# One-hot distances of the first half on TensorE, copies of the spread that walk the keys outside, later up loads and two rows moved

## What was changed

TensorE computes the distances of the first half's one-hot rows, both lists of four tokens in four matmuls of 512 columns (number by identity, plus identity by minus iota), into PSUM banks 0 and 1; ScalarE takes Abs from there in one or two instructions in place of seven. VectorE makes one weighted row in every second step, where it made one in each. The copies out of the spread's PSUM banks iterate over keys outside and tokens inside (runs of four in `W`), where they went over tokens outside. The up chunks are asked for once the last ring row has landed (before: the first once the row numbers were there, the next after the first half's dot products). `PRE` goes from 4 to 2: two more late slots are taken beside the up chunks, whose late additions start two chunks later. The split of chunk 0 (`u_high(0)` on ScalarE, `u_low(0)` on VectorE) moves from the end of the first half's spread to the middle and to the end of the pairs. One late ring row is taken before and one after the second half's weights, and two steps' key rows of the pairs are made before those weights are there. The transposed numbers of the second half go through PSUM bank 4 instead of 0, two steps earlier. Left out of the diff: four semaphores of the attention stage become one, and new semaphores are declared.

```diff
@@
 SPREAD_G = SLOTS // GS
-NUM1_AT = 16
+NUM1_AT = 14
+XRES_AT = 20
 PE_SLOTS = tuple(range(9, 118, 3))
@@
 TOPK_PARTS.update({(2 + j // 3, j % 3): 2 + j * 14 // 18 for j in range(18)})
-DVE_ROWS = 1
+DVE_EVERY = 2
 LATE_AT = (10, 74, 18, 82, 0)
...
 IDLE = 3
-PRE = 4
-LATE_ADD = 69
+PRE = 2
+LATE_ADD = 71
 QUARTER = D // 4
@@
         key12 = at("key12", [P, 2, SLOTS], 5)
+        key_r = at("key_r", [P, 2, SLOTS], 8, F32R)
+        iota_neg = at("iota_neg", [P, NKEYS], 7, F32R)
+        ident_r = at("ident_r", [P, P], 7.5, F32R)
         eidf = at("eidf", [P, SLOTS], 6)
@@
+        def dve_row(b):
+
+            return b % DVE_EVERY == DVE_EVERY - 1
+
+        def dve_rows(n):
+
+            return sum(dve_row(b) for b in range(n))
+
         def late_after(j):
@@
             sp.wait_ge(eidx_done, 8)
+            sp.wait_ge(down_used, SLOTS - len(PE_SLOTS))
+            sp.wait_ge(diag_done, len(PE_SLOTS))
+            sp.wait_ge(down_in[down_slot[-1]], 16 * down_turn[-1])
             for i in range(NKEYS):
-                if i == 1:
-                    sp.wait_ge(down_used, SLOTS - len(PE_SLOTS))
                 if i == 3:
@@
                 pe.wait_ge(num_done, 2)
-                pe.wait_ge(numT_done, 1)
+                pe.wait_ge(topk_read, 5)
                 for a in range(2):
                     for l in range(2):
-                        ins = mm(psum[a * PAIRS:(a + 1) * PAIRS, 0, l * P:(l + 1) * P], key12[:, l, 0:DENSE[1]], ident,
+                        ins = mm(psum[a * PAIRS:(a + 1) * PAIRS, 4, l * P:(l + 1) * P], key12[:, l, 0:DENSE[1]], ident,
                                  start=True, stop=True)
@@
+            def distances(b):
+
+                if b >= 1:
+                    pe.wait_ge(dist_done, b)
+                for l in range(2):
+                    o = psum[:, l, :]
+                    mm(o, key_r[:, 1 - l, :], ident_r[:, BT * b:BT * b + BT].unsqueeze(2).to_broadcast([P, BT, NKEYS]),
+                       start=True, stop=False)
+                    ins = mm(o, ident_r[:], iota_neg[:].unsqueeze(1).to_broadcast([P, BT, NKEYS]), start=False, stop=True)
+                ins.then_inc(dist_ps, 1)
+
             def spread(b):
-                pe.wait_ge(oh_ready, b + 1)
+                if dve_row(b):
+                    pe.wait_ge(oh_ready, dve_rows(b + 1))
                 pe.wait_ge(oh2_ready, b + 1)
@@
                     mm(psum[:, bank, 0:P], W[:, 1, 0, :], W[:, 1, 0, :], start=True, stop=True)
-                pe.wait_ge(oh_ready, NB + b + 1)
+                pe.wait_ge(oh_ready, dve_rows(NB) + b + 1)
                 for q in range(BT):
@@
             pe.wait_ge(diag_done, len(PE_SLOTS))
+            pe.wait_ge(wT_done, 1)
+            pe.wait_ge(iota_done, 1)
+            distances(0)
+            distances(1)
             for b in range(NB):
...
                     numbers_T_twice()
-                    pe.wait_ge(topk_read, 5)
+                if b == XRES_AT:
+                    pe.wait_ge(numT_done, 2)
                     for c in range(4):
...
                 spread(b)
+                if b + 2 < NB:
+                    distances(b + 2)
             weights_T_twice()
@@
                 act.wait_ge(num_ps, 1)
+                nc.scalar.copy(key_r[:], key12[:])
                 nc.scalar.copy(numT[:, 0].rearrange("p l t -> p (l t)"), psum[:, 0, 0:2 * P]).then_inc(numT_done, 1)
@@
                     ins = nc.scalar.copy(numT[rows_, 1, :, 0:PAIRS],
-                                         psum[rows_, 0, 0:2 * P].rearrange("p (l t) -> p l t", l=2)[:, :, rows_])
+                                         psum[rows_, 4, 0:2 * P].rearrange("p (l t) -> p l t", l=2)[:, :, rows_])
                 ins.then_inc(numT_done, 1)
@@
-            dists = [0]
-
             def one_hots_0(b):
-                par = b % 2
+                par, q0 = b % 2, int(dve_row(b))
                 if b >= 2:
                     act.wait_ge(W_ps, b - 1)
-                for q in range(BT):
-                    for l in range(2):
-                        if l == 0 or q >= DVE_ROWS:
-                            A(oh[:, l, par, q, :], iota128[:], ACT.Abs, bias=numT[:, 0, 1 - l, BT * b + q:BT * b + q + 1],
-                              scale=-1.0).then_inc(dist_done, 1)
-                            dists[0] += 1
-                act.wait_ge(dist_done, dists[0])
-                A(oh[:, 0, par], oh[:, 0, par], ACT.Relu, bias=1.0, scale=-1.0)
-                A(oh[:, 1, par, DVE_ROWS:], oh[:, 1, par, DVE_ROWS:], ACT.Relu, bias=1.0, scale=-1.0).then_inc(rows_done, 1)
+                act.wait_ge(dist_ps, b + 1)
+                both = oh[:, :, par].rearrange("p l q k -> p l (q k)")
+                if q0 == 0:
+                    A(both, psum[:, 0:2, :], ACT.Abs).then_inc(dist_done, 1)
+                    act.wait_ge(dist_done, b + 1)
+                    A(both, both, ACT.Relu, bias=1.0, scale=-1.0).then_inc(rows_done, 1)
+                else:
+                    cs = slice(q0 * NKEYS, BT * NKEYS)
+                    A(both[:, 0], psum[:, 0, :], ACT.Abs)
+                    A(both[:, 1, cs], psum[:, 1, cs], ACT.Abs).then_inc(dist_done, 1)
+                    act.wait_ge(dist_done, b + 1)
+                    A(both[:, 0], both[:, 0], ACT.Relu, bias=1.0, scale=-1.0)
+                    A(both[:, 1, cs], both[:, 1, cs], ACT.Relu, bias=1.0, scale=-1.0).then_inc(rows_done, 1)
                 act.wait_ge(rows_done, b + 1)
-                for q in range(DVE_ROWS, BT):
+                for q in range(q0, BT):
                     ins = A(oh[:, 1, par, q, :], oh[:, 1, par, q, :], ACT.Copy, scale=wT[:, BT * b + q:BT * b + q + 1])
...
                 act.wait_ge(W_ps, b + 1)
-                nc.scalar.copy(W[:, 1, :, BT * b:BT * b + BT].rearrange("p i t -> p t i"),
-                               psum[:, 2 + b % 2, :].rearrange("p (t i) -> p t i", i=NKEYS)).then_inc(W_out, 1)
+                nc.scalar.copy(W[:, 1, :, BT * b:BT * b + BT],
+                               psum[:, 2 + b % 2, :].rearrange("p (t i) -> p i t", i=NKEYS)).then_inc(W_out, 1)
...
                     t = a * PAIRS + BT * b
-                    ins = nc.scalar.copy(W[:, 0, :, t:t + BT].rearrange("p i t -> p t i"),
-                                         psum[:, bank + a, :].rearrange("p (t i) -> p t i", i=NKEYS))
+                    ins = nc.scalar.copy(W[:, 0, :, t:t + BT], psum[:, bank + a, :].rearrange("p (t i) -> p i t", i=NKEYS))
                 ins.then_inc(W_out, 1)
@@
                     numbers_out_pairs()
-                if b == NB - 6:
-                    act.wait_ge(eidx_done, HALVES * PEER_H // 2)
-                    u_high(0)
@@
                 spread_pairs_out(b)
+                if b == NB1 // 2:
+                    u_high(0)
             act.wait_ge(W_out, NB + NB1)
@@
                 if half == 1 and h0 == 0:
-                    dve.wait_ge(num_ps, 1)
+                    dve.wait_ge(numT_done, 1)
                 seq(ts(pab[:, 0, hs], pos[:, half, hs], 4, None, ALU.logical_shift_right))
@@
                 gelu_inner(a, g1, g2)
-                for j in range(PRE if half else 0):
-                    pre_dot(j)
+                if half == 1:
+                    pre_dot(0)
                 gelu_outer(half + 1, a, gw[half].rearrange("p h s -> p (h s)")[:, 0:DENSE[half]], g1, g2, w_done)
...
+                if not dve_row(b):
+                    return
                 if b >= 2:
                     dve.wait_ge(W_ps, b - 1)
-                for q in range(DVE_ROWS):
+                t = BT * b
+                ts(oh[:, 1, b % 2, 0, :], iota128[:], numT[:, 0, 0, t:t + 1], wT[:, t:t + 1],
+                   ALU.is_equal, ALU.mult).then_inc(oh_ready, 1)
+
+            def rows_pairs(b):
+
+                dve.wait_ge(W_ps, NB + b - 1)
+                n2 = numT[:, 1, 1, BT * b:BT * b + BT].unsqueeze(2).to_broadcast([P, BT, NKEYS])
+                tt(oh[:, 0, b % 2], iota128[:].unsqueeze(1).to_broadcast([P, BT, NKEYS]), n2, ALU.is_equal)
+
+            def weighted_pairs(b):
+
+                for q in range(BT):
                     t = BT * b + q
-                    ins = ts(oh[:, 1, b % 2, q, :], iota128[:], numT[:, 0, 0, t:t + 1], wT[:, t:t + 1],
-                             ALU.is_equal, ALU.mult)
-                ins.then_inc(oh_ready, 1)
-
-            def one_hots_pairs(b):
-
-                par, p0 = b % 2, BT * b
-                dve.wait_ge(W_ps, NB + b - 1)
-                n2 = numT[:, 1, 1, p0:p0 + BT].unsqueeze(2).to_broadcast([P, BT, NKEYS])
-                tt(oh[:, 0, par], iota128[:].unsqueeze(1).to_broadcast([P, BT, NKEYS]), n2, ALU.is_equal)
-                for q in range(BT):
-                    ins = ts(oh[:, 1, par, q, :], iota128[:], numT[:, 1, 0, p0 + q:p0 + q + 1], wT[:, p0 + q:p0 + q + 1],
+                    ins = ts(oh[:, 1, b % 2, q, :], iota128[:], numT[:, 1, 0, t:t + 1], wT[:, t:t + 1],
                              ALU.is_equal, ALU.mult)
@@
```

(37 more changed lines are left out.)

## The program it belongs to

```python
def peer(x, w_query, sub_keys_1, sub_keys_2, expert_down, expert_up):
    ...
    v1, i1 = lax.top_k(s1, PEER_TOPK)
    v2, i2 = lax.top_k(s2, PEER_TOPK)
    ...
    top_s, pos = lax.top_k(cand, PEER_TOPK)
    eidx = jnp.take_along_axis(cand_idx, pos, axis=-1)
    g = jax.nn.softmax(top_s, axis=-1)

    def chunk(args):
        xi, ei, gi = args
        u = expert_down[ei]                     # one row of 2048 per token and choice
        a = jax.nn.gelu(jnp.einsum('cd,ced->ce', xi, u)).astype(jnp.float32)
        w = (a * gi).astype(xi.dtype)
        return jnp.einsum('ce,ced->cd', w, expert_up[ei])
```

## Baseline

| what | before |
|---|---|
| median of 3 runs | 2085.68 us (2084.84 to 2085.79) |
| profiled execution | 2085.77 us; its span 2084.0 us |
| busy share of the span | TensorE 90%, VectorE 74%, ScalarE 43%, GpSimd 38% |
| moved by DMA | 620.13 MB, mean 298 GB/s |
| GB/s in 1200 to 1250 us, in 1500 to 1700 us | 427, 396 |
| granted TensorE clock in 1250 to 1306 us, in 1500 to 1700 us | 0.50, 1.00 |
| one dot product of VectorE, by the chain of waits | 2.21 us |
| one step of ScalarE in the first half's spread, by the chain of waits | 4.98 us (from 1239.12 to 1244.10) |
| of it: copy of W 0.95, seven distances 1.95, relu 0.63 + 0.42, three weighted rows 0.98 | us |
| one pairs step of the second half, by the chain of waits | TensorE 2.05 us, ScalarE 1.96 us |
| start of the first up chunk on TensorE | 1372.10 us |

### Its profile

The page is one execution under the profiler, slowest core; times in us unless marked ns, Lnnn a source line. Parts: engine busy times, 40 slices in busy tenths (PEclk is TensorE's granted clock), DMA queues, the critical chain, the costliest instruction groups (busy, mean ns, idle before and its releaser), DMA issues.

```text
span 2084.0 us, 28489 instructions
## 1 busy us (share of the span) xinstructions
PE 1867.4 (90%) x11459; PEld 1654.0 (79%) x11459; DVE 1542.0 (74%) x1872; ACT 902.7 (43%) x1283; POOL 796.2 (38%) x494
## 2 busy tenths in 40 slices
PE   8999999999999999788886344599999999999997
PEld 7989977999998799678885233478888888888886
DVE  5444446333455578999999988856788888999998
ACT  4333346334334432223231899653434444343443
POOL 1310300000000023655566777123454444777782
PEclk9999999999999999899998555699999999999999
DMA  7855530555566446999999999258999999999996
GB/s 256 292 202 171 174 121 22 182 181 182 183 221 241 162 156 227 420 426 426 426 417 395 427 427 398 112 184 309 381 400 410 386 387 381 373 395 404 400 390 253
DMA packets 142669, 620.13 MB, mean 298 GB/s; under 512 B 9680, under 2 KB 20192, under 8 KB 84464
## 3 DMA queue, kind: packets, MB, share of 16 engines
q0 software_dynamic: 46352, 336.11, 39.8%
q1 hardware_dynamic: 93712, 280.05, 36.9%
q10 hardware_dynamic: 2512, 2.75, 0.4%
HBM read 616.77 MB, written 2.10 MB: 297 GB/s over the span
## 4 chain that ended last, share of the span: by engine, by line
PE 68%; DVE 15%; ACT 9%; issue 5%; POOL 2%; DMA 2%; DVEq 0%; SPq 0%; ACTq 0%
PE psum L625 67%; DVE down_rows L2057 6%; ACT oh L1567 3%; ACT oh L1575 1%; ACT W L1580 1%; POOL c_lo L1211 1%; ACT oh L1571 1%; DMA down_rows<-in_peer_expert_down_dram,eidx 1%; DVE w_lo L1715 1%; POOL late_rows L1177 1%; ACT W L1588 1%; DMA u_raw<-in_peer_expert_up_dram 1%; ACT oh L1572 1%; DVE onehot L2017 0%; DVE onehot L2020 0%
## 5 line engine op out<-in xcount | busy, mean ns | idle before, releaser
L1715 DVE TENSOR_TENSOR w_lo<-raw,w_hi 128x2048 fp32r<-128x2048 f32 x124 | 291.4, 2350 | 349.1 <-ACT w_hi L1275 349.1
L1275 ACT CAST w_hi<-raw 128x2048 fp32r<-128x2048 f32 x124 | 236.2, 1904 | 415.5 <-PE psum L625 415.5
L625 PE MATMUL psum<-u_hi,c_hi 128*128 128x512 f32 x1024 | 399.5, 390 | 5.5 <-POOL c_lo L1211 4.6
L625 PE MATMUL psum<-u_lo,c_hi 128*128 128x512 f32 x1024 | 398.5, 389 | 0.0
L625 PE MATMUL psum<-u_hi,c_lo 128*128 128x512 f32 x1024 | 398.5, 389 | 0.0
L2161 DVE TENSOR_TENSOR u_lo<-u_raw,u_hi 128x2048 fp32r<-128x2048 f32 x128 | 303.6, 2372 | 98.3 <-ACT u_hi L1623 96.6
L2057 DVE CUSTOM_DVE_ANT_0 down_rows<-down_rows,xn 128x2048 f32<-128x2048 f32 x159 | 358.6, 2286 | 5.0 <-DMA down_rows<-in_peer_expert_down_dram,eidx 4.3
L1177 POOL DMA_INDIRECT down_rows<-in_peer_expert_down_dram,eidx x159 | 281.7, 1772 | 147.4 <-issue 44.0
L625 PE MATMUL psum<-act_hi,w_hi 128*128 128x256 f32 x1088 | 310.2, 285 | 4.4 <-DVE w_lo L1715 4.4
L625 PE MATMUL psum<-act_lo,w_hi 128*128 128x256 f32 x1088 | 308.7, 284 | 0.0
L625 PE MATMUL psum<-act_hi,w_lo 128*128 128x256 f32 x1088 | 308.6, 284 | 0.0
(11 more groups left out here) (302 smaller groups left out, 3093.4 us busy)
## 6 DMA issues: line engine op xcount, KB each, us to landing
u_raw<-in_peer_expert_up_dram SPq DMA_DIRECT2D x128, 1024.0 KB, 6.8
raw<-in_w_in_dram SPq DMA_DIRECT2D x76, 1024.0 KB, 5.0
raw<-in_w_out_dram SPq DMA_DIRECT2D x16, 1024.0 KB, 5.0
raw<-in_peer_w_query_dram SPq DMA_DIRECT2D x16, 1024.0 KB, 5.0
raw<-in_w_up_nsa_dram SPq DMA_DIRECT2D x8, 1024.0 KB, 4.9
raw<-in_w_up_fox_dram SPq DMA_DIRECT2D x8, 1024.0 KB, 5.0
cmp_w<-in_k_cmp_w_dram SPq DMA_DIRECT2D x4, 1024.0 KB, 10.7
cmp_w<-in_v_cmp_w_dram SPq DMA_DIRECT2D x4, 1024.0 KB, 10.7
```

The source lines that it names most:

```text
L625: return nc.tensor.matmul(*a, skip_group_check=True, **k)
L1275: nc.scalar.copy(w_hi[:, p % 2], raw[:, p]).then_inc(hi_done, 1)
L1715: tt(w_lo[:, p % 2], raw[:, p], f32(w_hi[:, p % 2]), ALU.subtract).then_inc(lo_done, 1)
```

## A guess before measuring

The prediction took ScalarE to pace the first half's spread, with VectorE waiting and DMA 0.98 busy, and VectorE to set the new dense-row end. Terms -19 - 5 + 0 + 1 = -23 gave 2062.5 us, range 2053 to 2072.

## Timing with the edit

Change in run time: -1.1%.

The changed kernel takes 2061.91 us (median of 4 runs, 2060.99 to 2064.81) against 2085.73 us of the kernel before, measured beside it again: a ratio of 0.9889 with a 95% interval of 0.9872 to 0.9906, so 1.1% faster. The profiled executions have spans of 2060.8 and 2084.0 us.

What follows compares the result with a forecast made beforehand.

Steps and rivals of the forecast that it cites:

- ScalarE paces the spread and VectorE waits for it: First half's spread: ScalarE, busy 55.30 of 56 us at 4.98 us a step, sets the pace; VectorE loses 12.3 us waiting.
- forecast step of 4.3 us: ScalarE's step in the first half's spread falls from 4.98 to about 4.3 us, less if the copies get cheaper.
- The dense rows end 19 us earlier: End of dense rows: VectorE sets it and loses 20 us of waits, weighted rows and u_low; counted as -19.
- DMA may hold back a few us of it: Before the dense rows' end: 6 MB fewer transfers save 15 us plus slack, so DMA may withhold a few of VectorE's 20.
- Minus 5 between the dense rows and the pairs: Last dense dot product to first weighted pairs row: 13.0 us become about 8 with fewer ring dots there, so -5.
- The pairs, between -2 and +2, taken as 0: Pairs, bound by TensorE as much as copies: -2 with cheaper copies to +2 for u_high among them, say 0.
- Plus 1 in the last stage, for 2% more DMA: Last stage: 64 additions over 57 chunks instead of 59 ask 2% more of DMA, at 0.98 busy: +1 us.
- The strongest way to the other side: Strided PSUM copies take 2 us instead of 1; the pairs' 32 add 32 us, ending near 2095; slower overall had chance 0.05.

## Review

### Why the prediction was right

The forecast was 2062.5 us in a range of 2053 to 2072; measured were 2061.9. In what follows, the spread is the making of the first half's `W`, the dense rows are VectorE's dot products beside it, whose end the second half's weights wait for, the pairs are the making of the second half's `W`, and the last stage streams the up chunks. The main cause of the gain is the relief of ScalarE in the first half's spread: with the distances and the copies both put back as they were and all else changed, the kernel took 2081.15 us, 19.2 more than the changed kernel's 2061.91. That includes the 16 weighted rows which VectorE gave to ScalarE, 5.5 us of VectorE's work; what they are worth without the rest was not measured. That the sum came within 0.6 us is in part luck: the pairs gained 1.3 us that were counted as 0, and the last stage lost 2.6 where 1 was counted. Point by point:

**ScalarE paces the spread and VectorE waits for it.** Right. Before, ScalarE was busy 55.30 of 56 us and a step took 4.98 us; VectorE waited 12.1 us for the spread. In the changed kernel ScalarE is busy 32.88 of 50 us, waits for TensorE, and VectorE waits 1.1 us in all, for rows. The forecast step of 4.3 us, "less if the copies get cheaper", came out as about 3.85 of work in a step without VectorE's row (1.02 and 1.06 for distances and relu, 1.3 for four weighted rows, 0.47 for the copy) and about 3.7 in one with it.

**The dense rows end 19 us earlier.** Right in size: from the opening of the spread to that end went 168.1 us before and 148.7 after. The forecast added up VectorE's work and waits: 12.3 us of waits, 5.5 for 16 rows, 2.3 for the moved split of chunk 0, less something for DMA. One part of this step missed: VectorE was to set the new end, but the chain of waits there runs through GpSimd's gathers and the landing of the last one, 16.15 us behind its issue. It changed the size little, since VectorE waits only 1.1 us for rows. The two reliefs of ScalarE do not add up. The copies put back alone cost this piece nothing (148.9 us), the distances put back alone 8.0, and both together 17.7: once ScalarE's step is below what VectorE and DMA need, by estimate 4.0 to 4.3 us a step (1.75 dot products of 2.2 to 2.4 us, half a weighted row of 0.34, and 1.75 MB at 427 GB/s), a further cut buys nothing there. TensorE's distances suffice for this piece; the new copies alone, put into the kernel before, bring 9.5 us of it, and that kernel took 2075.38 us.

**DMA may hold back a few us of it.** Right in kind. With ScalarE slow, the transfers moved away from this stretch bring next to nothing: with both reliefs undone and the loads still late the piece was 1.7 us shorter than before, and 1.8 us of ScalarE's work had left it. With ScalarE out of the way they count: with the up loads asked for early again it grew by 3.7 us, not by their full price of 9.8 (4.2 MB at 427 GB/s), since the engines moved 410 GB/s there and could move 427.

**Minus 5 between the dense rows and the pairs.** Right: 13.0 to 7.8 us. With four late slots (choices of tokens whose sums only the last stage needs) done early again instead of two it was 12.2 us.

**The pairs, between -2 and +2, taken as 0.** They came out at -1.3. The copies there fell from 1.07 to 0.59 us on average, but TensorE's matmuls fill the loop, so halving ScalarE's part frees little. It does pay for the split of chunk 0 that now stands among them: with the old copies the pairs took 39.2 us and not 35.8.

**Plus 1 in the last stage, for 2% more DMA.** This step failed in its reason, though its size is small. The last stage got 2.6 us longer, but so it did, by 1.8 us, in the kernel before with the new copies alone, which has the old number of rows there. What all the other kernels share is a lower granted clock at its start. Windows of the kernel before and of the changed kernel, their first 6 us of the up chunks:

```profile
1372.00:1378.00 6.00, 5.90 (x26) 4.93 (x27) 4.76 (x2) 1.42 (x3) 2.62 (x1) 1.00 0.38 153
```

```profile
1346.30:1352.30 6.00, 6.00 (x19) 4.77 (x20) 4.60 (x3) 1.02 (x2) 2.60 (x1) 0.72 0.42 165
```

At a mean of 0.72 of full speed, 6 us hold by estimate 0.28 x 6 = 1.7 us less work: the larger part of the 2.6. The rest is open and within the spread of 1.3 us between kernels with the same last stage. DMA cost nothing that shows: TensorE waited 3.5 us in the last stage of the changed kernel, and 5.5 before.

**The strongest way to the other side**, that copies reading PSUM with a stride would take 2 us, for a time near 2095. That figure still counts the 19 us of the spread, which the same sentence gives up: without them its terms give 2085.7 - 5 + 32 + 1, near 2114 us. The copy went the other way: 0.57 us instead of 1.04. The slow part of the old copy was its write, one value every 512 bytes of `W`; the new one writes runs of four values, 16 bytes, and reads with the stride instead. A third copy of the same 128x512 from PSUM, in order on both sides, takes 0.587 us; the old one read in order too, so its extra 0.45 us belong to the write. The Trainium skill, page "SBUF — State Buffer", section "Door 1: The DMA port swizzle (why `[64,N]` ≈ `[32,N]`)", says that SBUF has lines of 16 bytes and that an access which crosses to a new line pays. The halving of the copy agrees with that.

### What to carry to other kernels

Where several engines run close together, price a relief by the distance to the next limit, not by its own size: here about 1.2 us a step came off ScalarE (4.98 to about 3.75 of work) and only 0.6 of it counted (19.4 us over 32 steps, VectorE's own saved work among it). A saturated transfer share is no proof that transfers set the end: in the kernel before, 417 GB/s over the spread stood beside 12 us of VectorE waiting for something else, and in the changed kernel, at 410 GB/s, the transfers are in the chain of waits. The chain tells the two apart, the share does not. And when a ScalarE copy that transposes must have a stride on one side, try it on the PSUM side, with the SBUF side in runs of four floats.

### What the runs showed of the hardware

A ScalarE read of PSUM that takes one float every 512 bytes costs no more than one in order. The group of ring copies in the kernel before, in order on both sides, from 1100 to 1200 us:

```profile
L1597 ACT COPY rT<-psum 128x512 f32<-128x512 f32 x16 | 9.0, 587 | 19.0 <-PE psum L968 17.8 <-issue 1.2
```

It takes 587 ns for the same 128x512 as the new copy's 567 to 590. The Trainium skill, page "PSUM — Partial Sum Buffer", section "Specifications (TRN2)", has PSUM in lines of 8 bytes, with patterns that are not contiguous slowing matmuls; for ScalarE's reads this trace shows no such cost.

TensorE's granted clock at the first up chunk was 1.00 in the kernel before and 0.72 to 0.75 over 6 us in the seven other kernels, though TensorE had been about as busy just ahead of it: 2.72 of 6 us in the kernel before, 3.17 of 5.8 in the changed one. Both of its levels, 1.2 and 2.4 GHz, are in such a mean. What decides between the two cases was not settled.

The added distances raised the clock of the first half's spread (0.52 to 0.78 over 1154 to 1300 us) and thereby shortened the spread's own matmuls, from 430 ns to 340 on average; with the distances back on ScalarE the clock was 0.52 again and the matmuls took 428 ns. None of that is on the path. The DMA engines held 427 GB/s over 146 us in the kernel with early up loads and in the one with the new copies alone; the Trainium skill, page "DMA: Bandwidth & Descriptors", section "Specifications", gives 435 GB/s as the ceiling of the fabric, and the trace comes within 2% of it.
